# An encoder block on eight cores: the score banks are released by the end of the exponential, without a separate increment by ScalarE

**Profiler page.** How to read it: one execution, slowest core, us unless ns; L and a number is a source line. 1 busy time by engine, 2 the same in 40 slices (tenths; PEclk the granted TensorE clock), 3 DMA queues, 4 the chain that set the end, 5 groups by cost and what they waited for, 6 DMA issues and landing times.

```text
span 4671.8 us, 57421 instructions; the slowest of 8 cores (4638.7 to 4671.8 us)
## 1 busy us (share of the span) xinstructions
PE 4353.7 (93%) x21700; PEld 1900.4 (41%) x21700; DVE 1418.9 (30%) x1847; ACT 1416.9 (30%) x1652; POOL 139.1 (3%) x267
## 2 busy tenths in 40 slices
PE   6799989998996699999999999989999999999995
PEld 3433333333332244444444444434444444444442
DVE  0022323224436442223511212264222352121225
ACT  1377777777776411112101010111111210101011
POOL 0000000000000000000000000000000000000000
PEclk9999999999998799999999999989999999999998
DMA  7711231123114136457443444364535745344442
GB/s 118 120 27 39 57 66 37 24 57 67 40 22 77 40 73 145 72 117 135 91 81 65 81 74 80 72 153 97 145 72 118 134 73 82 68 80 76 74 73 90
DMA packets 52457, 375.48 MB, mean 80 GB/s; under 512 B 6112, under 2 KB 10464, under 8 KB 13664
## 3 DMA queue, kind: packets, MB, share of 16 engines
q0 software_dynamic: 37872, 317.21, 38.0%
q1 hardware_dynamic: 14320, 54.60, 3.3%
HBM read 668.01 MB, written 20.97 MB: 147 GB/s over the span
## 4 chain that ended last, share of the span: by engine, by line
PE 82%; DVE 6%; DMA 5%; issue 3%; ACT 3%; DVEq 0%; ACTq 0%; POOL 0%; POOLq 0%; PEldq 0%
PE ps L570 23%; PE ps L581 19%; PE ps L632 9%; PE ps L481 6%; PE ps L531 6%; PE ps L477 4%; DMA sb_arena<-xt 4%; PE ps L502 4%; PE ps L649 2%; PE ps L620 2%; PE ps L640 2%; PE ps L542 2%; DMA sb_arena<-wall 1%; ACT sb_arena L735 1%; DVE ps L890 1%
## 5 line engine op out<-in xcount | busy, mean ns | idle before, releaser
L570 PE MATMUL ps<-sb_arena 128*128 128x512 bf16 x5120 | 1134.1, 385 | 45.7 <-DVE sb_arena L974 17.8
L581 PE MATMUL ps<-sb_arena 128*128 128x512 bf16 x4096 | 885.7, 379 | 6.0 <-DVE sb_arena L966 6.0
L570 PEld LDWEIGHTS ps<-sb_arena 128*128 128x128 bf16 x5120 | 506.0, 99 | 674.8 <-issue 90.0
L742 ACT ACTIVATE sb_arena<-ps,sb_arena 128x1024 bf16<-128x1024 f32 x630 | 701.1, 1113 | 188.0 <-PE ps L502 106.4
L581 PEld LDWEIGHTS ps<-sb_arena 128*128 128x128 bf16 x4096 | 400.5, 98 | 489.3 <-issue 6.9
L797 ACT ACTIVATE sb_arena<-ps 128x512 f32<-128x512 f32 x256 | 152.9, 597 | 1410.5 <-PE ps L581 1407.5
L531 PE MATMUL ps<-sb_arena 128*128 128x512 bf16 x1516 | 475.7, 393 | 8.2 <-DVE sb_arena L911 2.2
L632 PE MATMUL ps<-sb_arena 128*128 128x512 bf16 x2048 | 453.0, 379 | 1.3 <-DVE sb_arena L1013 1.3
L481 PE MATMUL ps<-sb_arena 128*128 128x512 bf16 (+1 forms) x1408 | 354.3, 385 | 73.3 <-DMA sb_arena<-xt 69.7
L502 PE MATMUL ps<-sb_arena 64*128 64x512 bf16 x1516 | 300.4, 394 | 86.5 <-ACTq L763 81.8
L974 DVE TENSOR_TENSOR sb_arena<-sb_arena 128x512 bf16<-128x512 f32 x256 | 177.1, 692 | 656.0 <-ACT sb_arena L797 656.0
(11 more groups left out here) (85 smaller groups left out, 2391.1 us busy)
## 6 DMA issues: line engine op xcount, KB each, us to landing
sb_arena<-wall POOLq DMA_DIRECT2D x224, 1024.0 KB, 8.6
sb_arena<-xt POOLq DMA_DIRECT2D x33, 2048.0 KB, 16.1
sb_arena<-xr SPq DMA_DIRECT2D x16, 1024.0 KB, 20.0
out<-sb_arena SPq DMA_DIRECT2D x16, 1024.0 KB, 4.0
sb_arena<-wqkv POOLq DMA_DIRECT2D x4, 3072.0 KB, 23.3
at_scratch<-sb_arena SPq DMA_DIRECT2D x32, 128.0 KB, 1.7
sb_arena<-at_scratch SPq DMA_DIRECT2D x2, 2048.0 KB, 10.7
sb_arena<-ln_g SPq DMA_DIRECT2D x4, 1024.0 KB, 14.8
```

The lines of the kernel that those rows point to most:

```text
L570: ins = h.matmul(out=psum[:, bank, :], lhsT=x_of(bi, hf * 8 + c), rhs=w[:, c, :], start=(hf == 0 and c == 0), stop=(hf == 1 and c == 7))
L581: ins = h.matmul(out=psum[:, bank, :], lhsT=w[:, c, (f % 2) * 128:(f % 2 + 1) * 128], rhs=xT[:, s, c, :], start=(c == 0), stop=(c == 15))
L742: ins = h.activation(out=E, in_=s_in, func=AF.Exp, bias=tabs[:, col:col + 1], scale=SCALE)
```

**Starting point.**

- time, median of 3 runs: 4675.84 us (4672.64 to 4677.36)
- profiled execution: 4673.33 us, span of its slowest core 4671.8 us
- spans of the eight cores: 4638.7 to 4671.8 us
- busy, whole span: TensorE 93%, VectorE 30%, ScalarE 30%
- 1000 to 1100 us (attention, with projections): TensorE 94.49 us busy, ScalarE 75.06, VectorE 28.60
- 1490 to 1510 us (last pair, no projections): TensorE 13.19 us busy, ScalarE 13.24, VectorE 15.57
- exponential of a step (`L742`, 128x1024): 1113 ns
- waits of score matmuls for ScalarE's queue, 1400 to 1612 us: 37.0 us in 36 waits

**Reference program.**

```
s = einsum('bqhcd,bkhcd->bhcqk', q_blk, k) * scale
p = softmax(s + bias[None, :, None], axis=-1)      # bias = -slope_h * |q_pos - k_pos|
w = p[:, :, 0] - lam * p[:, :, 1]
o = einsum('bhqk,bkhd->bqhd', w, v)
o = o * rsqrt(mean(square(o)) + LN_EPS) * sub_gain * (1 - lambda_init)
```

**Modification.** TensorE's wait for a slot names the event that ScalarE or the activation itself already signals: for a step the end of its exponential (`e_done`), for a reciprocal item the end of the second activation (`r_done`), for a root item likewise (`rl_done`); nothing for an idle item. ScalarE's wait for its own exponential and its increment of `sfree` are gone.

```diff
-        sfree = [sem("sfree%d" % i) for i in range(2)]
...
                     if body >= 2:
-                        e.wait_ge(sfree[sl], body // 2)
+
+                        prev = items[body - 2]
+                        if prev["kind"] == "st":
+                            e.wait_ge(e_done, prev["step"] + 1)
+                        elif prev["kind"] == "zb":
+                            e.wait_ge(r_done, prev["tile"] + 1)
+                        elif prev["kind"] == "ms":
+                            e.wait_ge(rl_done, prev["tile"] + 1)
...
                     h.activation(out=rl, in_=rl, func=AF.Exp, scale=-0.5).then_inc(rl_done, 1)
-
-                if it["kind"] == "st":
-                    e.wait_ge(e_done, it["step"] + 1)
-                h.sem_inc(sfree[sl], 1)
```

**Outcome.** Change in run time: -0.37%.

| | before | after |
|---|---|---|
| median of the undisturbed executions, first comparison | 4673.9 us | 4656.9 us |
| ratio, 95% interval | | 0.9963 (0.9948 to 0.9978) |
| the same pair on a second chip | 4672.2 us | 4656.1 us, ratio 0.9960 (0.9941 to 0.9978) |
| profiled execution | 4673.33 us | 4658.34 us |
| span of its slowest core | 4671.8 us | 4656.8 us |

Executions in which one half of the chip ran at a visibly lower granted clock are left out of all medians and ratios. The kernel became 0.4% faster, about 17 us: the forecast called "within 0.2%" likeliest, with 4672 us, and its range ended at 4659 us, 2 us above what was measured.

A forecast was written before the change was run, and what follows sets the result against it. The prediction took TensorE as busy through most of attention, with ScalarE slack and 81.8 us of score-matmul waits. Gain 16 us (13 hop, 3 own wait) against 10 to 15 us lost gave 4672 us, range 4659 to 4686 us.

The forecast's parts named there:

- within 0.2%: Whole kernel: time stays within 0.2% of the time before, chance 0.56; faster by over 0.2% had 0.27, slower 0.17.
- The shorter hop: Attention, exponential's end to score matmul: hop falls from 0.24 us towards 0.09 us; 0.14 us times 91 waits, some 13 us gained.
- about 0.2 us per step, but that is mostly slack; I add 3 us: Attention steps: ScalarE no longer waits for its own completion, about 0.2 us per step, mostly slack; 3 us gained.
- The loss by the later release: Attention, reciprocal and root items: banks released at the second activation's end, up to 1.0 us later; about 15 us lost, part caught up.
- what is gained or lost there reaches the end: After attention: TensorE work that waits for no other core, so attention's gain or loss carries through to the kernel's end.

**Why the prediction was wrong.**

The main cause of the 17 us: ScalarE no longer waits for the end of its own exponential. Where steps follow each other without projection work in between, ScalarE, not TensorE, set the pace before, and there an exponential started every 1.35 us; after, one starts every 1.02 us, and TensorE is soon the limit. What follows speaks of the attention less its waits for x: the time from a core's first score matmul to the first activation of its last reciprocal item, without the time in which a projection waited for the DMA of the layer's input x, mean of the eight cores. It fell from 1386.0 to 1360.2 us, by 25.8 us. With ScalarE's own wait alone put back into the changed kernel it was 1376.6 us: 16.4 of the 25.8 us are gone, 13.0 of them in stretches without projection work. The kernel then took 4666.2 us against 4676.4 us before, 0.9980 of the time in place of 0.9963; these two ratios overlap in their intervals, the attention times of the single cores do not (1373.6 to 1382.0 us against 1356.6 to 1365.4 us).

Point by point:

- **The shorter hop was right in kind and too large in size.** The hop from the exponential's end to the score matmul was forecast to fall from 0.24 us to about 0.09 us; it fell to 0.14 us. The forecast gave it 13 us (0.14 us times 91 waits). The 0.09 us were read between VectorE and ScalarE, not between ScalarE and TensorE. With a relay through SyncE, which makes the hop 0.22 us but leaves ScalarE free, the attention lost 5.1 of its 25.8 us of gain. With the hop short and ScalarE's own wait kept, 9.4 us remained; that includes ScalarE's dropped increment, since exponentials in a row then started every 1.29 us instead of 1.35.
- **The failed step: "about 0.2 us per step, but that is mostly slack; I add 3 us".** This term was 16.4 us of the attention. The slack was read from ScalarE's share of busy time over stretches full of projections (75 of 100 us). The rows that speak against it were there, though they do not give its price: in the kernel before ScalarE stood idle behind its own exponential 294 times before another `L742`, 73.1 us in all, and in the first items, which have no projections, those gaps were what TensorE's waits came from:

```profile
ACT sb_arena L742 <- ACT sb_arena L742: 73.1, 294, 0.5
```

```profile
198.04 0.39 PE L502 MATMUL ps<-sb_arena 64*128 64x512 bf16 x2 [0.40 <-ACTq L763]
...
200.75 0.39 PE L502 MATMUL ps<-sb_arena 64*128 64x512 bf16 x2 [0.40 <-ACTq L763]
```

  Both are of the kernel before, the waits of ScalarE first, then the timeline of TensorE at the start. A score matmul waits 0.40 us on every second step here, because two exponentials take 2.7 us while TensorE needs about 2.05 us for the same two steps (after, in this stretch, without a gap). The forecast also took 0.2 us per step for the wait; wait and increment together were 0.33 us (1.35 - 1.02), as the overlap of consecutive exponentials came on top of the gap.

- **The loss by the later release was oversized.** The forecast took 10 to 15 us for the banks of reciprocal and root items, which are now freed at the end of the second activation. The mechanism is in the trace: on the profiled core 7 score matmuls wait for a reciprocal's second activation, 6.3 us in all. But putting the early release back brought 1.7 us in the time (4654.4 against 4656.1 us, within the uncertainty) and 1.8 us in the attention, as most of the waits moved to the exponentials: the score matmuls waited 65.3 us in all with it and 66.2 us without. One single example with a delay of 1.0 us had been multiplied by 8 without asking what the matmul would have met next.
- **A give-back that the forecast did not have.** The forecast added up what the steps gain and carried it to the end ("what is gained or lost there reaches the end"), without asking what else the attention waits for. After the last projection of a pair, GpSimd issues the loads of the next pair's weights and x, and the next projections start 16 items into the new pair of heads. The loads take as long as before, while the steps reach that point sooner. The issue of the loads, the last score matmul before the projection, and the projection, before:

```profile
192.26 1.06 POOL L1140 DMA_DIRECT2D sb_arena<-xt  x2
...
213.27 0.39 PE L502 MATMUL ps<-sb_arena 64*128 64x512 bf16 x2 [0.40 <-ACTq L763]
227.64 1.87 PE L481 MATMUL ps<-sb_arena 128*128 128x512 bf16 x4 [13.99 <-DMA sb_arena<-xt]
```

  and after:

```profile
191.43 1.07 POOL L1142 DMA_DIRECT2D sb_arena<-xt  x2
...
207.62 0.39 PE L508 MATMUL ps<-sb_arena 64*128 64x512 bf16 x2
227.06 1.44 PE L480 MATMUL ps<-sb_arena 128*128 128x512 bf16 x3 [19.04 <-DMA sb_arena<-xt]
```

  From the issue of x to the projection it is 35.4 us before and 35.6 us after. From the first score matmul (191.83, then 191.00) to the last one shown it is 21.44 us before and 16.62 us after: these 4.8 us are all but 0.2 us of the 5.05 us by which the wait grew. On average of the eight cores the wait at this place grew from 12.7 to 17.1 us, at the same place of the next pair from 3.6 to 7.9 us and of the third from 0.2 to 3.0 us; over the attention from 16.5 to 27.9 us. With the later loads cut out of both kernels the change brought 30.4 us (4652.5 to 4622.1 us) in place of 17.

- **The balance, and the part of luck.** Forecast: 13 + 3 us gained, 10 to 15 us lost, 4 us left. Measured: 25.8 us gained in the attention, the loss by the later release of reciprocal and root items (about 2 us by the run without it) already in them, and 11.4 us given back, which leaves 14.4 us there. That the time came out only 2 us below the forecast range is luck in part: the forecast had put the net gain of the steps some 22 us too low (4 against 25.8 us), and the give-back, which it did not have, took 11.4 us of that away again.

The sum on the slowest core of each profile: 0.8 us earlier at the first score matmul (191.8, then 191.0), 12.0 us in the attention (from there to the first matmul of the second phase, `L570` at 1611.9 us, it was 1420.1 us; to the same one after, `L576` at 1599.1 us, it is 1408.1 us), 2.2 us in the second phase, whose cause was not looked for: 15.0 us, the difference of the spans.

What stays open is how the 9.4 us divide between the hop, the increment and the small loss by the later release: the relay puts 5.1 us on 0.08 us of hop, but it may be worth less where ScalarE is slowed by its own wait. Two profiles of the changed kernel differ by 1.1 us in the same figure (1360.2 and 1361.3 us), so parts of 1 to 2 us are not resolved.

**What to carry to other kernels.**

Here an engine that waited for its own instruction only to pass the signal on paid twice, with the gap (0.15 to 0.27 us) and with the overlap between instructions that it gave up (about 0.1 us); attach the signal to the instruction, and let the waiting engine name it. Read whether an engine has slack in the stretches where its neighbour has least work, not in the mean of a stage, and count its gaps behind itself there. And before a gain is carried to the end, look for a transfer that starts at a fixed point behind it: what the work in front of it saves, the wait for it can take back, here 4.8 us saved at the start of the attention against a wait that grew by 5.05 us.

**What the runs showed of the hardware.**

- Exponentials of 128x1024 from PSUM started 1.00 us apart where only ScalarE limited them, and 1.02 us on average of 17 in a row, though each one shows 1115 ns. A wait for its own exponential brought it to 1.29 us, wait and increment together to 1.35 us.
- A signal from one engine to another cost 0.14 to 0.15 us from the end of the exponential to the start of the matmul, 0.22 us through SyncE, and 0.23 to 0.24 us through ScalarE's own wait and increment. The relay through SyncE, which had little else to do, was thus no slower than ScalarE's own increment.
- The two cores of a pair (0 and 1, 2 and 3, and so on) differ by 23 to 39 us in their spans, in the profiles of before and after, and the longer one is the one that waits longer for x. Which of the two it is changes between executions of the same kernel (core 0 took 4626.7 us and core 1 4651.4 us in one, 4654.5 and 4626.5 us in another). The cores of the kernel after:

```profile
core 4: 4652.0 us, clock 0.973
core 5: 4613.8 us, clock 0.976
core 6: 4617.7 us, clock 0.977
core 7: 4656.8 us, clock 0.973
```

  Cores 4 and 7 waited 30.8 and 34.1 us for x after their first score matmul, cores 5 and 6 19.3 and 22.5 us. "HBM Reference" of the Trainium skill, section "Specifications (TRN2)", says that the two cores of a domain share its bandwidth; one long and one short core in each pair would fit with that, but no run here changed the traffic of the neighbour alone, so the cause is not shown. With the later loads cut out of both kernels the pairs still differ by 15.5 to 24.4 us, so the waits for x are not all of it.
